# Releasing the fourth expert weight piece at the issue of the first gather instead of at its landing

### Which function is being tuned?

```python
def hier_moe(x, g2, r_g, r_e, w_gate, w_up, w_down):
    h = rmsnorm(x, g2).reshape(b * t, d)                 # d = 1024
    ...                                                  # group by argmax, top 2 of its 4 experts, gates
    hg = jnp.einsum('nd,edf->nef', h, w_gate)            # 16 experts, f = 256
    hu = jnp.einsum('nd,edf->nef', h, w_up)
    a = jax.nn.silu(hg) * hu * gates.astype(h.dtype)[..., None]
    return jnp.einsum('nef,efd->nd', a, w_down).reshape(b, t, d)
```

### What does the change do?

A new semaphore, `first_sent`, is raised by GpSimd by an instruction of its own behind the indirect transfer in its program. SyncE waits for it ahead of the fourth piece, where it waited for the gather's arrival. TensorE's wait for the gathered rows stays, and so do the waits ahead of the fifth and the seventh piece.

```diff
-        h_stored, h_last = count("h_stored"), count("h_last")
+        h_stored, h_last, first_sent = count("h_stored"), count("h_last"), count("first_sent")
...
                     if i == N_DENSE + 3:
-                        sp.wait_ge(*hs_in[0].at("hs", "m", 0))
+                        sp.wait_ge(*first_sent.at("first"))
                     if i == N_DENSE + 4:
                         sp.wait_ge(*h_last.at("h"))
                     if i == N_DENSE + 6:
                         sp.wait_ge(*hs_in[1].at("hs", "m", 1))
...
                     pool.indirect_dma_start(first_rows, None, h_rows[0:TP * P, :], bass.IndirectOffsetOnAxis(ifirst[:, 0:1], 0),
                                             bounds_check=TP * P - 1, oob_is_err=False).then_inc(*hs_in[0].inc("hs", "m", 0, by=16))
+                    pool.sem_inc(*first_sent.inc("first"))
```

### Where does the old version spend its time?

How to read it: one execution, slowest core, us unless ns; L and a number is a source line. 1 busy time by engine, 2 the same in 40 slices (tenths; PEclk the granted TensorE clock), 3 DMA queues, 4 the chain that set the end, 5 groups by cost and what they waited for, 6 DMA issues and landing times.

```text
span 935.7 us, 13401 instructions
## 1 busy us (share of the span) xinstructions
PE 894.7 (96%) x4836; PEld 432.5 (46%) x4836; DVE 400.9 (43%) x1039; ACT 242.6 (26%) x495; POOL 185.8 (20%) x259
## 2 busy tenths in 40 slices
PE   9999999999999999989799999999999999999991
PEld 6444355556546544333444344455564464433330
DVE  2403225577538646111163032357764575741123
ACT  3211256643102021111131113566420111211110
POOL 2243201331101111110035042013312011111100
PEclk9999999999999999999999999999999999999996
DMA  9716004351015999999583060043410179999996
GB/s 344 288 56 258 23 1 134 97 173 55 2 45 210 339 413 410 420 418 379 219 321 116 4 278 1 0 142 103 169 46 23 63 297 360 421 386 420 420 350 240
DMA packets 38619, 197.48 MB, mean 211 GB/s; under 512 B 6520, under 2 KB 6648, under 8 KB 22672
## 3 DMA queue, kind: packets, MB, share of 16 engines
q1 hardware_dynamic: 19456, 136.04, 36.2%
q0 software_dynamic: 14736, 45.72, 14.2%
q10 hardware_dynamic: 4352, 14.76, 4.4%
HBM read 175.16 MB, written 27.79 MB: 217 GB/s over the span
## 4 chain that ended last, share of the span: by engine, by line
PE 86%; DMA 7%; DVE 4%; issue 2%; ACT 2%; ACTq 0%; DVEq 0%; SPq 0%; POOLq 0%; POOL 0%
PE ps L729 78%; PE ps L727 7%; DMA vc<-in_w 4%; DMA cat<-y_rows 1%; DMA hT<-h_rows,igat 1%; PE ps L745 1%; DMA y_rows<-hn,isca 1%; DVE hT L1608 0%; DVE tmp L1686 0%; DVE tmp L1741 0%; DVE hT L2182 0%; ACT L1430 0%; ACT L1384 0%; ACT L1418 0%; ACT ring L1418 0%
## 5 line engine op out<-in xcount | busy, mean ns | idle before, releaser
L729 PE MATMUL ps<-ring,hT 128*128 128x512 f32 (+4 forms) x1200 | 404.2, 583 | 5.9 <-DMA vc<-in_w 2.7
L729 PEld LDWEIGHTS ps<-ring,hT 128*128 128x128 f32 (+2 forms) x1200 | 153.6, 158 | 210.0 <-issue 206.4
L729 PE MATMUL ps<-ring,cat 128*128 128x512 f32 (+3 forms) x496 | 211.0, 598 | 0.0
L729 PEld LDWEIGHTS ps<-ring,cat 128*128 128x128 f32 (+2 forms) x496 | 74.2, 168 | 80.8 <-issue 79.1
L2182 DVE TENSOR_TENSOR hT<-ps,par 128x512 f32<-128x512 f32 x48 | 31.1, 686 | 131.0 <-PE ps L727 126.0
L670 POOL DMA_INDIRECT y_rows<-hn,isca x24 | 24.1, 1004 | 214.9 <-ACT hn L1512 210.5
L549 POOL TENSOR_TENSOR st<-st,half 128x1 f32<-128x1 f32 (+3 forms) x60 | 63.0, 1050 | 11.1 <-POOL st L547 10.7
L1629 DVE TENSOR_REDUCE st<-sqj 128x8 f32<-128x512 f32 x20 | 13.5, 681 | 111.5 <-ACT sqj L1346 111.4
L547 POOL TENSOR_SCALAR st<-st 128x1 f32<-128x1 f32 (+3 forms) x60 | 16.3, 272 | 222.6 <-DVE st L1629 81.7
L729 PE MATMUL ps<-hT,ring 128*128 128x512 f32 x128 | 57.1, 599 | 0.7 <-DVE tmp L1686 0.7
L1512 ACT COPY hn<-ps 128x1024 f32<-128x1024 f32 x22 | 22.3, 1012 | 87.6 <-PE ps L729 81.6
(11 more groups left out here) (295 smaller groups left out, 1080.2 us busy)
## 6 DMA issues: line engine op xcount, KB each, us to landing
ring<-in_w SPq DMA_DIRECT2D x80, 1024.0 KB, 11.3
kc<-in_w SPq DMA_DIRECT2D x12, 1024.0 KB, 15.6
vc<-in_w SPq DMA_DIRECT2D x12, 1024.0 KB, 15.8
v<-in_w SPq DMA_DIRECT2D x10, 1024.0 KB, 14.3
kva<-in_w SPq DMA_DIRECT2D x10, 1024.0 KB, 14.7
kc<-in_ck POOLq DMA_DIRECT2D x32, 256.0 KB, 3.7
vc<-in_cv POOLq DMA_DIRECT2D x32, 256.0 KB, 3.2
h_rows<-qk ACTq DMA_DIRECT2D x10, 512.0 KB, 2.6
```

Source lines behind the costliest of these rows:

```text
L729: ins = pe.matmul(out, lhsT, rhs, start=start, stop=stop, skip_group_check=loose)
```

### How fast was the old version?

| | before |
|---|---|
| median of 3 runs | 936.6 us |
| profiled execution, its time | 937.48 us |
| its span | 935.7 us |
| TensorE (PE) busy | 894.7 us, 96% |
| VectorE (DVE) busy | 400.9 us, 43% |
| ScalarE (ACT) busy | 242.6 us, 26% |
| GpSimd (POOL) busy | 185.8 us, 20% |
| SyncE's weight queue (q1) | 136.04 MB, 36.2% of 16 engines' span |
| GpSimd's queue (q0) | 45.72 MB, 14.2% |

### Did it help?

The kernel now needs 0.61% more time.

| | before | after |
|---|---|---|
| median | 936.60 us (9 runs, 934.23 to 941.44) | 943.39 us (9 runs, 939.42 to 946.59) |
| ratio to before | | 1.0061, 95% interval 1.0035 to 1.0086 |
| span of the profiled execution | 935.7 us | 941.7 us |
| TensorE (PE) busy | 894.7 us | 896.5 us |
| weight queue (q1) | 136.04 MB | 136.04 MB |

What follows compares the result with a forecast made beforehand. The prediction took TensorE to set the pace, waiting for data; 2 x (0.6 - 0.2) = 0.8 us on 936.6 gave 937.4 us, between 935.2 and 939.8, with chances of 0.08 faster, 0.73 within 0.3% and 0.19 slower.

Steps and rivals of the forecast that it cites:

- The first gather has about 0.3 us of slack in the first layer and none in the second: At the first gather, a later landing is absorbed by about 0.3 us in the first layer, nothing in the second.
- The piece leaves when the gather's issue ends, 1.17 us after its start: On SyncE, the fourth weight piece goes at about 300.06 us in the first layer, some 3.4 us earlier.
- The piece falls onto the gather's last microsecond or so, and the landing comes 0.3 to 1.2 us later: In the DMA engines, contention with the early piece delays the first gather, costing roughly 0.6 us a layer on TensorE's path.
- Only the fourth piece moves, as the fifth and sixth still wait for the last row store: In the weight queue, only 1 MB moves earlier; the seventh piece still waits for the second slot's gather.
- Some 0.2 us a layer come back at the second gather: The tail of the fourth to sixth pieces overlaps the second gather less, a gain of 0.2 us a layer.
- The 2.7 us that the prediction gave as all waits for late weights: TensorE's waits for late weights, 2.7 us in all, claimed to move only as far as the second gather does.
- The sum, 0.8 us: Over both layers, cost less gain: 2 x (0.6 - 0.2) = 0.8 us added to 936.6 us.

### Why was the prediction wrong?

The main cause of the 0.6% is the first gather's late landing: the fourth weight piece stands ahead of it in the DMA engines. The gather's first packet moved 3.97 and 3.74 us after its start (first and second layer), where it had been 1.87 and 1.79, and its rows were turned 2.60 and 1.45 us later, measured from the gather's start. With the release moved behind an instruction that GpSimd executes after the gather, the first packet was back at 1.87 us and the time at 940.26 us beside 937.46 before, a ratio of 1.0021 instead of 1.0061. With the landing awaited as well, and the new increment kept, the kernel took 935.97 us beside 937.46 (ratio 0.9995, interval 0.9978 to 1.0013): no loss that can be measured.

Point by point:

- *The first gather has about 0.3 us of slack in the first layer and none in the second.* Right in kind, too small in the first layer: a landing 3.5 us later turned the rows 2.60 us later there, so about 0.9 us were absorbed, and 0.15 us in the second (1.6 against 1.45). TensorE's waits for this gather went from none listed to 4.5 us in two.
- *The piece leaves when the gather's issue ends, 1.17 us after its start.* Wrong, and the step that failed first. In the changed kernel both have the same start, 298.68 us, and again 763.14. A semaphore increment of its own, behind an indirect transfer in GpSimd's program, did not wait for that transfer's 1.17 us on GpSimd; the sequencer passed it at 298.44 us. So the piece was in the queues first.
- *The piece falls onto the gather's last microsecond or so, and the landing comes 0.3 to 1.2 us later.* Wrong in order and in size. The piece came ahead of the gather's first packets: in the 2 us from 300.6 us on, 93 of 93 packets were weights. The landing was 3.5 us later in the first layer (7.9 against 4.4) and 1.6 us in the second (6.0 against 4.4). A piece of 1 MB takes 2.5 us at the 426 GB/s that the windows show (an estimate), which is about what the first packet lost (2.1 and 2.0 us). The further 1.4 us of the first layer came while the gather's packets shared the engines with those of the last row store. Where the piece did leave behind the gather, 1.51 us after its start, the landing came at 4.5 and 4.2 us: at that moment even the 0.3 us would have been too much.
- The Trainium skill, "DMA: Bandwidth & Descriptors", section "Queues, rings and completion order", says that each DMA engine alternates between its queues, but only after draining a whole packet of one queue, which is typically 9 to 17 descriptors. The trace is in keeping with this: the 93 packet records are all of weights, and the gather's first packet is 2.1 us late. That an engine's whole share of a piece, 8 rows of 8 KB, counts as one such packet is not shown, since the packet records do not name the engine.
- *Only the fourth piece moves, as the fifth and sixth still wait for the last row store.* True of the waits, but the store itself was not in the sum. It is issued after the piece and served behind it: 5.6 us to land instead of 2.9 in the first layer, 3.7 instead of 3.1 in the second, so that the fifth piece left 9.35 and 7.46 us after the gather's start instead of 6.63 and 6.90. In the changed kernel this cost little that the profile shows: the second gather was not late, and the waits for late weights rose from 5.0 to 5.8 us.
- *Some 0.2 us a layer come back at the second gather.* About right: it took 4.38 and 4.31 us where it had taken 4.40 and 4.75, together 0.46 us. The 2.7 us that the prediction gave as all waits for late weights were one row of two; with the other, 2.3 us, they are 5.0 us.
- *The sum, 0.8 us.* From the first gather's start to the first matmul on weights the two profiles differ by 4.34 us in the first layer (13.42 against 9.08) and by 1.55 in the second (9.92 against 8.37), 5.9 us of the 6.0 between the spans. In the first layer 2.60 us of it is the later start of the turning and 1.59 the turning itself, 3.54 us at the lower clock against 1.95.

Had the piece left about when the prediction says, the time would have been inside the stated range, but not for its reasons. With the release behind the gather the piece left 1.51 us after its start and the ratio was 1.0021 (1.0007 to 1.0036); on the 936.6 us of the kernel before that is about 938.6 us, an estimate, inside the stated 935.2 to 939.8 and above 937.4. The landing was not late there, so the added time lies elsewhere, and its place is open. In that profile's first layer the late store (5.2 us) held the next two pieces back by 2.3 us and the second gather met them (6.3 us); in its second layer the second gather was not late. Holding the sixth piece back as well cured the gather (4.40 us) and left the kernel at 940.92 us beside 936.14.

The clock is part of the changed kernel's profile, and not a cause that the runs separate from the wait. The kernel before has a stretch of 3.4 us at the lower clock near its first gather too, from 300.8 us on instead of 306.9. With the new increment kept and the landing awaited, the turning matmuls took 3.34 us at the lower clock and the time was still 935.97 us. Among runs with the same mean granted clock of 0.986, the changed kernel took 943.39 and 941.58 us and the kernel before, in 19 further runs, 936.11, 937.09 and 938.56, still 5.2 us apart in the mean. The one attempt to keep the clock up, filler in the first layer that outlasted the landing by about 2 us, left the kernel at 943.58 us; how much the clock costs stays open.

### What carries over to other kernels?

A hold that keeps bulk data away from a small transfer on the critical path must last at least until the small one is ahead in the queues, and an increment placed behind a transfer in the program is no proof of that: it was passed before the gather's own 1.17 us had begun. Only the hold until the landing cost nothing here (935.97 us beside 937.46). Before releasing a large load earlier, list every small transfer issued within the next few microseconds, the stores that gate later loads among them: here the gather moved its first packet 2.1 us later and the row store landed 2.7 us later. And check whether the earlier load was wanted at all; here no matmul was waiting for the fourth piece.

### What was not expected of the hardware?

- The semaphore increment overtook the gather's own 1.17 us on GpSimd: it was passed at 298.44 us, and SyncE's transfer and the gather both begin at 298.68 us. When the increment was the completion of a memset instead, SyncE's transfer began 1.51 us after the gather.
- Fair sharing did not occur within 2 us: with the issue of a 1 MB piece begun together with it, a gather of 92 rows of 4 KB moved its first packet 2.1 us later than without the piece. Sending that piece 5.3 us ahead of the gather gave nearly the same first packet (3.95 us after the gather's start) as sending it together with the gather (3.97 us). Sending it 1.51 us behind the gather's start left the first packet at 1.87 us.
- The delay passes on through a store: landing 2.3 us late (5.2 against 2.9 us), it held two pieces back by 2.3 us, onto a gather that then took 6.3 us. This was seen in one layer of two. Holding one of the pieces back cured the gather (4.40 us) and came with waits for late weights of 8.5 us instead of 4.6, for 940.92 us in all.
- The clock falls to its lower level for 3.4 us near the first gather in kernels with and without the loss: from 300.8 us on in the kernel before, from 306.9 us on with the change, from 302.8 us on with the landing awaited.
